# A mixture-of-experts encoder block: rows dealt over blocks of eight partitions, and another order at both ends of the expert loop

**Trace summary.** The page is one execution under the profiler, slowest core; times in us unless marked ns, Lnnn a source line. Parts: engine busy times, 40 slices in busy tenths (PEclk is TensorE's granted clock), DMA queues, the critical chain, the costliest instruction groups (busy, mean ns, idle before and its releaser), DMA issues.

```text
span 1021.2 us, 17370 instructions
## 1 busy us (share of the span) xinstructions
PE 953.6 (93%) x6750; PEld 421.5 (41%) x6750; DVE 373.6 (37%) x953; ACT 235.1 (23%) x470; POOL 134.3 (13%) x152
## 2 busy tenths in 40 slices
PE   7999999979999879999999998998999998998676
PEld 4444488744456433334333333333333333332132
DVE  1057895394463842212211221211121211211487
ACT  1224712362232011112111111111111111121013
POOL 3000411010000201111211111111111111110000
PEclk9999999988999979999999999998999999998798
DMA  8014213026005758999999999999999999999882
GB/s 292 1 41 166 81 43 125 1 85 255 1 2 186 300 228 316 407 393 409 408 400 415 399 396 390 383 395 376 383 396 388 384 392 396 379 395 416 325 336 89
DMA packets 60809, 285.15 MB, mean 279 GB/s; under 512 B 9920, under 2 KB 20416, under 8 KB 33888
## 3 DMA queue, kind: packets, MB, share of 16 engines
q1 hardware_dynamic: 46656, 250.90, 62.1%
q0 software_dynamic: 14112, 33.68, 8.5%
HBM read 271.96 MB, written 29.36 MB: 295 GB/s over the span
## 4 chain that ended last, share of the span: by engine, by line
PE 68%; DMA 15%; DVE 12%; issue 2%; ACT 1%; SPq 1%; DVEq 0%; POOLq 0%; ACTq 0%
PE ps L1816 27%; PE ps L1839 13%; DMA arena<-in_w_e_up 10%; PE ps L1670 6%; PE ps L1503 5%; PE ps L1588 4%; PE ps L1804 4%; DMA arena<-y_rows 4%; DVE arena L1021 2%; DVE top L1019 2%; DVE arena L1362 1%; DMA arena<-in_w_in 1%; PE ps L1719 1%; PE ps L1650 1%; PE ps L1640 1%
## 5 line engine op out<-in xcount | busy, mean ns | idle before, releaser
L1816 PE MATMUL ps<-arena 128*32 128x512 f32 x3072 | 354.6, 615 | 16.3 <-DMA arena<-in_w_e_up 16.2
L683 ACT ACTIVATE arena<-ps 128x512 f32<-128x512 f32 (+5 forms) x260 | 139.5, 575 | 304.1 <-PE ps L1839 147.5
L1816 PEld LDWEIGHTS ps<-arena 128*32 128x32 f32 x3072 | 96.9, 113 | 232.5 <-issue 214.4
L1839 PE MATMUL ps<-arena 128*32 128x512 f32 x1536 | 173.6, 592 | 0.0
L1310 DVE SCALAR_TENSOR_TENSOR arena<-ps,slot_v,arena 128x256 f32<-128x256 f32 x48 | 23.2, 484 | 317.9 <-ACT arena L882 317.9
L654 POOL DMA_INDIRECT y_rows<-arena,idx_s x48 | 48.9, 1018 | 484.2 <-DVE arena L1317 484.2
L1839 PEld LDWEIGHTS ps<-arena 128*32 128x32 f32 x1536 | 49.3, 110 | 114.2 <-issue 114.1
L882 ACT ACTIVATE arena<-ps 128x256 f32<-128x256 f32 x48 | 18.4, 384 | 327.7 <-PE ps L1816 327.7
L1503 PE MATMUL ps<-arena 128*128 128x512 f32 x176 | 78.7, 604 | 2.6 <-DMA arena<-in_w_in 2.6
L1317 DVE COPY arena<-ps 128x512 f32<-128x512 f32 x48 | 33.2, 692 | 119.1 <-PE ps L1839 119.1
L1804 PEld LDWEIGHTS ps<-ident,arena 128*128 128x128 f32 x384 | 47.1, 195 | 45.3 <-issue 38.3
(11 more groups left out here) (267 smaller groups left out, 718.0 us busy)
## 6 DMA issues: line engine op xcount, KB each, us to landing
arena<-in_w_e_gate SPq DMA_DIRECT2D x64, 1024.0 KB, 9.8
arena<-in_w_e_up SPq DMA_DIRECT2D x64, 1024.0 KB, 21.4
arena<-in_w_e_down SPq DMA_DIRECT2D x64, 1024.0 KB, 22.0
arena<-y_rows SPq DMA_DIRECT2D x12, 1024.0 KB, 17.4
arena<-in_w_in SPq DMA_DIRECT2D x8, 1024.0 KB, 5.1
arena<-in_w_out SPq DMA_DIRECT2D x2, 2048.0 KB, 9.5
arena<-y_rows SPq DMA_DIRECT2D x8, 512.0 KB, 7.8
arena<-in_x SPq DMA_DIRECT2D x4, 512.0 KB, 5.2
```

The source lines that it names most:

```text
L683: return a.activation(o, i, ACT.Copy)
L1816: last = m(ps[c * QUAD:(c + 1) * QUAD, 2 + i2(r), :], xgT[:, i2(r), k * P + c * QUAD:k * P + (c + 1) * QUAD], w[:, :, k], start=k == 0, st ...
L1839: last = m(ps[c * QUAD:(c + 1) * QUAD, 5 + half, :], heT_x[:, i2(r), k * P + c * QUAD:k * P + (c + 1) * QUAD], w[:, k, half * 512:(half + ...
```

**Starting point.**

| what | us |
|---|---|
| median of 3 runs | 1023.94 (1023.52 to 1024.27) |
| the profiled execution | 1022.96 |
| its span in the trace | 1021.2 |
| TensorE busy | 953.6 (93% of the span) |
| VectorE busy | 373.6 (37%) |
| ScalarE busy | 235.1 (23%) |
| GpSimd busy | 134.3 (13%) |
| DMA queue of the direct transfers, busy share of 16 engines | 62.1% (250.90 MB) |
| DMA queue of gathers and scatters | 8.5% (33.68 MB) |

**Computes.**

```python
def moe_ffn(x, ...):                      # t: (512, 1024) float32
    scores = sigmoid(t @ w_router)
    ...                                   # 4 of 8 groups, then 8 experts of 64 for each token
    gates = zeros((T, 64)).at[tokens, e_idx].set(w)
    def expert(acc, (wg, wu, wd, g)):     # wg, wu: (1024, 256), wd: (256, 1024)
        h = silu(t @ wg) * (t @ wu)
        return acc + g[:, None] * (h @ wd)
    routed = scan(expert, 0, all 64 experts)
    shared = (silu(t @ w_s_gate) * (t @ w_s_up)) @ w_s_down
    return routed + shared
h = layer_norm(ALPHA * h + moe_ffn(h), ln2_g, ln2_b)
```

**Change tried.**

- Slot numbers are no longer compared with a row that counts 0, 1, 2, ... along the partitions. In `slot_own`, partition 8b + i of the 96 has the number b + 12i; in `slot_tail`, partition 8b + i of the 32 has the number j + 3b + 12i for the j-th of three rounds. A token's n-th place in an expert so goes to block n mod 12 of eight partitions, where before it went to partition n.
- The rows of ln2 are read during the routing, before the load of expert 7; before, they were read in the last body. The late shared expert's down weights are read later than before.
- The first body: the gate and up product of round 0 comes before its slots; the slots of round 3 are worked out inside the gate and up product of round 1 (`ahead`); both tiles' `shared_y` follow each other.
- The last body: VectorE adds one or two early pairs a round, where before it added three, two and one; the pairs (2, 0) and (2, 2) are added behind the last body, and `late_m` for tile 2 is awaited later.
- The end: rows k = 5 of tiles 2 and 3 are summed by TensorE in PSUM, no longer by VectorE; the centred values go to places of their own (`z_at`); the adds stand in another order.

```diff
@@ -152,6 +152,7 @@
                    (0, 6): 12288 + 2048, (1, 6): 12288 + 4096, (2, 6): 18432, (3, 6): 18432 + 2048}
         ROW_AT = {(0, 4): 4096, (1, 4): 4096 + 1024, (2, 4): 38144 + 2048, (3, 4): 0,
                   (0, 5): 6144 + 4096, (1, 5): 6144 + 5120, (2, 5): 12288, (3, 5): 12288 + 1024}
+        z_at = [at(start, DM) for start in (28672, 6144 + 2048, 28672, 6144)]
         ws_gu_2 = at(22528, 2, KD, DE)
         ws_dn_2 = at(22528 + 4096, 2, DM)
         hT_2 = at(42240, 2, KD, P)
@@ -163,7 +164,8 @@
         lower = sb("lower", [P, P])
         dist = sb("dist", [P, SEQ])
         keep = sb("keep", [P, SEQ])
-        slot_id = sb("slot_id", [P, P])
+        slot_own = sb("slot_own", [P, CAP])
+        slot_tail = sb("slot_tail", [P, 3, QUAD])
         tok_id = sb("tok_id", [P, NT])
         norm_row = sb("norm_row", [P, DV])
         bias_row = sb("bias_row", [P, NE])
@@ -450,6 +452,9 @@
             load_gate_up(expert(0, 2), 2)
             load_down(expert(0, 2), 2)
 
+            sp.wait_ge(S["sh_y"], 2 * AHEAD)
+            sp.dma_start(ln2_g, ln2_g_in[0:1, :].broadcast_to([P, DM])).then_inc(S["ld_ln2"], 16)
+            sp.dma_start(ln2_b, ln2_b_in[0:1, :].broadcast_to([P, DM])).then_inc(S["ld_ln2"], 16)
             sp.wait_ge(S["meta_v"], 1)
             load_gate_up(expert(0, 7), 4)
             load_down(expert(0, 7), 4)
@@ -516,20 +521,18 @@
                 loads_of(n)
             loads_of(n_end, last=True)
             i_end = sp.snap(n_end * ROUNDS)
-            sp.dma_start(ws_dn_2, w_s_down[0].rearrange("(p k) n -> p k n", k=2)).then_inc(S["ld_sdn"], 16)
             sp.wait_ge(S["early_v"], 1)
             load_rows(2, 0)
-            sp.wait_ge(S["early_v"], 2)
-            load_rows(2, 2)
             sp.wait_ge(S["gu_m"], 4 * i_end + 20)
             load_rows(3, 0)
             load_rows(3, 2)
+            sp.wait_ge(S["early_v"], 2)
+            load_rows(2, 2)
 
             one_more = sp.snap(n_end * 32 + 16)
             sp.wait_ge(Y_ST[1], one_more)
             sp.wait_ge(Y_ST[2], one_more)
-            sp.dma_start(ln2_g, ln2_g_in[0:1, :].broadcast_to([P, DM])).then_inc(S["ld_ln2"], 16)
-            sp.dma_start(ln2_b, ln2_b_in[0:1, :].broadcast_to([P, DM])).then_inc(S["ld_ln2"], 16)
+            sp.dma_start(ws_dn_2, w_s_down[0].rearrange("(p k) n -> p k n", k=2)).then_inc(S["ld_sdn"], 16)
 
             stored = sp.snap(n_end * 32 + 32)
             sp.wait_ge(Y_ST[0], stored)
@@ -595,7 +598,11 @@
                             pattern=[[1, NG], [-1, NG]], channel_multiplier=0)
             g.iota(dist[:], pattern=[[-1, SEQ]], base=SEQ - P, channel_multiplier=1,
                    allow_small_or_imprecise_dtypes=True)
-            g.iota(slot_id[:], pattern=[[1, P]], base=0, channel_multiplier=0, allow_small_or_imprecise_dtypes=True)
+
+            g.iota(slot_own[:].rearrange("p (b i) -> p b i", i=8), pattern=[[1, CAP // 8], [CAP // 8, 8]], base=0,
+                   channel_multiplier=0, allow_small_or_imprecise_dtypes=True)
+            g.iota(slot_tail[:].rearrange("p j (b i) -> p j b i", i=8), pattern=[[1, 3], [3, QUAD // 8], [CAP // 8, 8]],
+                   base=0, channel_multiplier=0, allow_small_or_imprecise_dtypes=True)
             g.iota(tok_id[:], pattern=[[P, NT]], base=0, channel_multiplier=1, allow_small_or_imprecise_dtypes=True)
             g.memset(keep[:].rearrange("p (c s) -> p c s", s=CHUNK)[:, :, 0:1], 0.0).then_inc(S["consts"], 1)
 
@@ -1280,10 +1287,10 @@
                 if not early:
                     dve.wait_ge(S["idxm"], i - 1)
                 q, j = r // 3, r % 3
-                v.tensor_tensor(place[:, i2(r), :, 0:CAP], slot_id[:, 0:CAP].unsqueeze(1).broadcast_to([P, NT, CAP]),
+                v.tensor_tensor(place[:, i2(r), :, 0:CAP], slot_own[:].unsqueeze(1).broadcast_to([P, NT, CAP]),
                                 item(e0 + (4 * q + j)).unsqueeze(2).broadcast_to([P, NT, CAP]), ALU.is_equal)
                 v.tensor_tensor(place[:, i2(r), :, CAP:P],
-                                slot_id[:, j * QUAD:(j + 1) * QUAD].unsqueeze(1).broadcast_to([P, NT, QUAD]),
+                                slot_tail[:, j].unsqueeze(1).broadcast_to([P, NT, QUAD]),
                                 item(e0 + (4 * q + 3)).unsqueeze(2).broadcast_to([P, NT, QUAD]), ALU.is_equal)\
                     .then_inc(S["place_v"], 1)
 
@@ -1318,6 +1325,8 @@
 
             def body(i0, n, e0, e_next, first=False, last=False):
                 if first:
+                    indices(0, 0)
+                    placed(2, 2, 0)
                     hidden(0, 0, 0, True)
                     indices(1, 1)
                     placed(3, 3, 0)
@@ -1336,13 +1345,12 @@
                     hidden(i0 + r, r, n, first and r < 2)
                     y_half(i0 + (r - 1), (r + 5) % ROUNDS, n if r else n - 1)
                     if last and r == 3:
-                        for key in ((0, 0), (0, 2), (1, 0)):
-                            add_rows(*key)
+                        add_rows(0, 0)
                     if last and r == 4:
-                        for key in ((1, 2), (2, 0)):
-                            add_rows(*key)
+                        add_rows(0, 2)
+                        add_rows(1, 0)
                     if last and r == 5:
-                        add_rows(2, 2)
+                        add_rows(1, 2)
 
             def add_rows(t, k):
 
@@ -1375,10 +1383,10 @@
                 v.tensor_scalar(idx_p[:, i:i + 1], slot_v[:, i, 0:1], BIG, None, ALU.add).then_inc(S["pre_v"], 1)
 
             first_indices(0)
-            v.tensor_tensor(place_2[:, :, 0:CAP], slot_id[:, 0:CAP].unsqueeze(1).broadcast_to([P, NT, CAP]),
+            v.tensor_tensor(place_2[:, :, 0:CAP], slot_own[:].unsqueeze(1).broadcast_to([P, NT, CAP]),
                             item(2).unsqueeze(2).broadcast_to([P, NT, CAP]), ALU.is_equal)
             v.tensor_tensor(place_2[:, :, CAP:P],
-                            slot_id[:, 2 * QUAD:3 * QUAD].unsqueeze(1).broadcast_to([P, NT, QUAD]),
+                            slot_tail[:, 2].unsqueeze(1).broadcast_to([P, NT, QUAD]),
                             item(3).unsqueeze(2).broadcast_to([P, NT, QUAD]), ALU.is_equal).then_inc(S["place2_v"], 1)
 
             first_indices(1)
@@ -1393,19 +1401,16 @@
 
             dve.wait_ge(S["st_h"], 16 * NT)
             shared_y(0)
+            shared_y(1)
             for c in range(1, MAXC):
                 ins = positions(c)
             link(ins)
             link(v.tensor_copy(column(6), R[5]))
             link(v.tensor_tensor_scan(flat(R[7]), keep[:, 0:NT * NE], flat(chosen), 0.0, ALU.mult, ALU.add))
             link(v.tensor_scalar(column(5), R[7], -1.0, None, ALU.add))
-            shared_y(1)
             link(v.tensor_tensor(R[5], R[5], column(6), ALU.subtract))
             link(v.tensor_copy(column(7), R[5]))
             v.tensor_tensor(column(8), R[5], column(7), ALU.subtract).then_inc(S["meta_v"], 1)
-            indices(0, 0)
-            placed(2, 2, 0)
-
             dve.wait_ge(S["nch_ready"], 1)
             n_mid = dve.value_load(n_int[0:1, 0:1], min_val=BODIES - 2, max_val=BODIES * MAXC - 2)
             n_end = dve.snap(n_mid + 1)
@@ -1418,8 +1423,7 @@
             y_half(i0 + 5, 5, n_end)
 
 
-            dve.wait_ge(S["late_m"], 1)
-            link(v.scalar_tensor_tensor(acc[:, 2], acc[:, 2], ALPHA, y_in[2, 0][:, 0], ALU.mult, ALU.add))
+            add_rows(2, 0)
             add_rows(3, 0)
             add_rows(3, 2)
 
@@ -1445,7 +1449,7 @@
             def centred(t):
                 if t == 0:
                     dve.wait_ge(S["ld_ln2"], 32)
-                link(v.scalar_tensor_tensor(y_in[t, 0][:, 0], acc[:, t], nmean[:, t:t + 1], ln2_g, ALU.add, ALU.mult))
+                link(v.scalar_tensor_tensor(z_at[t], acc[:, t], nmean[:, t:t + 1], ln2_g, ALU.add, ALU.mult))
 
             def finished(t):
                 dve.wait_ge(S["sq2_a"], 2 * t + 2)
@@ -1453,27 +1457,28 @@
                 dve.wait_ge(S["rs2_v"], t + 1)
                 for half in range(2):
                     cols = slice(half * 512, (half + 1) * 512)
-                    v.scalar_tensor_tensor(acc[:, t, cols], y_in[t, 0][:, 0, cols], rs[:, t:t + 1], ln2_b[:, cols],
+                    v.scalar_tensor_tensor(acc[:, t, cols], z_at[t][:, cols], rs[:, t:t + 1], ln2_b[:, cols],
                                            ALU.mult, ALU.add).then_inc(S["fin_h"], 1)
 
+            add_rows(2, 2)
+            late_h(2)
+            dve.wait_ge(S["late_m"], 1)
+            link(v.scalar_tensor_tensor(acc[:, 2], acc[:, 2], ALPHA, y_in[2, 0][:, 0], ALU.mult, ALU.add))
             add_rows(0, 4)
             add_rows(1, 4)
-            late_h(2)
-            add_rows(2, 4)
-            add_rows(3, 4)
             add_rows(0, 5)
+            late_h(3)
+            add_rows(1, 5)
             add_rows(0, 6)
             less_mean(0)
             centred(0)
-            add_rows(1, 5)
-            late_h(3)
```

(24 more changed lines are left out.)

**Effect.** The edit saved 0.85% of the run time.

| | before | changed |
|---|---|---|
| median of 5 runs, us | 1024.13 (1023.52 to 1026.78) | 1014.97 (1010.93 to 1017.22) |
| span of the profiled execution, us | 1021.2 | 1009.2 |

The ratio is 0.9915, 95% interval 0.9887 to 0.9943: 8.7 us faster (0.0085 x 1024.13), between 5.8 and 11.6 us; the medians lie 9.2 us apart. The profiled execution of the changed kernel is the fastest of its five (1010.93 us), so its trace shows somewhat more gain than the median has. TensorE's mean granted clock is 0.975 of full speed in it, against 0.965.

The account below looks back on a forecast made before the run. The prediction took the weight stream to bound the expert loop. It summed 14 us from dealing the rows, 3 us at the head and 9 us in the last body to 26 us, so 998 us, range 984 to 1012 us.

Parts of the forecast that it names:

- the direction: Whole kernel: it gets faster, chance 0.91, against 0.03 for within 0.2% and 0.06 for slower.
- The weight stream bounds the loop: Expert loop: the weight stream is the limit; with TensorE never waiting, the DMA engines are fully busy at 406 GB/s.
- The dealing gives 3 us a body, 14 us in all: Expert loop: if engines serve blocks of eight partitions, dealt rows bring back the missing DMA share, 3 us a body, 14 us.
- What the loop could give back: Expert loop: waits and slower products lose at most about 5.9 us a body, 24 to 29 us over the loop.
- the missing 0.03 of DMA share: Later loop body: mean DMA share is 0.97; the rest comes back if engines are tied to blocks, 2.3 us of 76.4 us.
- The head, 3 us: Before the first expert product: shared sums come sooner and slots are not awaited, 4 us, partly swallowed by weights, so 3 us.
- The last body and the end, 9 us: Last body: fewer VectorE sums, norm rows moved, two sums on TensorE give 9 us; y-row read-back then bounds the end.
- The slower kernel that was named as the strongest way out: Loop: rows reach engines by partition modulo a small number, dealt rows crowd some, costing 3 us a body: 1032 us.

**Why the prediction was wrong: the direction held, the loop's term did not.**

**The main cause of the measured outcome.** The change made the kernel 8.7 us faster (1024.13 to 1014.97 us in medians, ratio 0.9915), and all of it comes from the order of the work at the two ends of the loop. With only the order changed and the slot numbers as of old the kernel took 1012.59 us, 10.5 us less than the one before beside it; with only the slot numbers changed it took 1023.68 us, 1.4 us more, an interval that holds zero. The order of the first body alone gave 5.3 us, that of the last body and the end alone 6.2 us.

**The weight stream bounds the loop: right, but through the fullest engines and not through the sum of the bytes.** The changed kernel's TensorE still waits 16.7 us for gate and up weights in six waits. With half of each reloaded down weight left out the waits vanished and the kernel took 978.79 us. But they also vanished with every byte kept, when the rows were dealt over groups of four partitions.

**The dealing gives 3 us a body, 14 us in all: wrong, this is the step that failed.** The prediction took a DMA engine to serve one block of eight neighbouring partitions. It named this as a condition, and yet put the term into the sum at its full size, with no row of the trace that showed the unit. Alone, the dealing over blocks of eight gave nothing (1.4 us more, within noise), and the DMA share of a body stayed at 0.96 to 0.97. The idea of uneven engines was right, the unit was not. Dealing the same rows over groups of four partitions, with nothing else changed from the kernel before, took 992.19 us, 30 us less, with no wait for weights left.

An arithmetic that fits all three placements supposes that an engine serves two separate groups of four, that both groups are of the same kind (both the first half of a block of eight, or both the second), and that both lie among the first 64 partitions or both among the last 64. With 64 rows in the 96 own places, numbers along the partitions fill the first 64, so eight engines have 8 rows in each gather and scatter. Dealing over blocks of eight puts five or six rows in each block, always in its first places: the first group of four is full and the second has one or two, so eight engines have 8 rows again. With the share of the fourth expert, 64 / 3 = 21.3 rows, a round has 85.3 rows, and dealing over groups of four gives each of 16 engines 5.3. The traces name no engine, so which two groups belong together is not shown. The unevenness is: with the dealing over blocks of eight a load of weights completed its first eight of sixteen parts within 0.7 us and its ninth only 11.1 us behind the first, the last 15.0 us behind; with the dealing over groups of four all sixteen came within 2.4 us (medians from 500 to 900 us).

The Trainium skill, "DMA: Bandwidth & Descriptors", section "The descriptor swizzle", says of a 1 MiB transfer over 128 partitions that each engine writes two groups of four partitions 32 apart, engines 0 to 7 the first 64 partitions and engines 8 to 15 the rest. If that rule also holds for gathers and scatters that skip rows, an engine's two groups are of the same kind as supposed above, the dealing over eight gains nothing and the dealing over four does; the runs agree, 1023.68 against 992.19 us. The section "Specifications" of this page of the Trainium skill gives eight partitions per engine as a convention: read as eight neighbours, the measured 1023.68 us is against it; as a count it fits.

**What the loop could give back: the cap held, the part taken of it was too small.** The prediction capped the loop's loss at 24 to 29 us. The trace before has 16.2 us of waits for weights and 10.2 us by which the five products behind them exceed 7.07 us, 26.4 us in all. But the prediction then took the missing 0.03 of DMA share as what could be won, 2.3 us a body, rounded up with the clock to 3. With the dealing over groups of four the waits and the slow products behind them were gone, and the expert part, from the first product to the last down product, took 578.1 us instead of 607.2 us; 3.0 of these 29.1 us are a shorter wait for VectorE in the last body (5.4 instead of 8.5 us). A mean share of 0.97 does not show that a load has landed only when its last part has. The packets ran a little slower too: 0.327 us for 8192 bytes, against 0.317 us.

**The head, 3 us: right in mechanism, too small.** The new order at the head saves 4.4 us up to the first product, close to the 4 us that the prediction started from, and alone gave 5.3 us of time (3.4 to 7.4). The prediction held that the weight stream swallows a part. It does not: with the head's order alone the expert part took 605.3 us, before 607.2 us. By the kernel's code loads are released by products, so an earlier start shifts the stream as a whole.

**The last body and the end, 9 us: right in mechanism, too large.** TensorE's wait of 8.5 us for VectorE and the slow product behind it (9.81 us, now 7.07 us) are gone. With them the last body saves 12.0 us in the traces, and the last down product starts at 955.28 instead of 971.71 us. But TensorE now arrives ahead of the transfers, and the read-back of the y rows, which the prediction had named as the bound, takes back more than the 2.2 us that its sum set aside (8.5 + 2.7 against 9): from the start of that product to the end of the span it is 53.9 us instead of 49.5 us, 4.4 us more, with VectorE's waits for y rows at 7.6 instead of 0.8 us, the last scatter at 8.60 instead of 5.42 us and the last y rows at 17.91 instead of 7.45 us. With 2.75 MB of the late shared expert's weights left out the changed kernel took 1007.29 us, some 6 to 8 us less, and VectorE's waits for y rows fell to 0.2 us, so transfers bound this end. Alone, the order of last body and end gave 6.2 us (4.1 to 8.3). How much of this each of its parts gives (the norm rows, the sums spread out, the two sums on TensorE, the later down weights) is not shown.

**The sum.** Predicted 14 + 3 + 9 = 26 us; measured by parts 0 + 5.3 + 6.2 = 11.5 us, and 8.7 us (5.8 to 11.6) in the whole. The predicted 998 us and its range, 984 to 1012 us, lie below the measured 1014.97 us, and 14 of the 17 us of distance are the dealing's term. The slower kernel that was named as the strongest way out, 1032 us with rows crowded on some engines, did not come. By the arithmetic above the rows stayed crowded, on other engines, as much as before. The figure does not follow from the prediction's own terms either: 3 us a body lost, with 3 and 9 us still won at the ends, gives some 1026 us.

**What to carry to other kernels.**

When gathers and scatters that skip rows share the DMA engines with a stream that bounds the kernel, spread the rows evenly over groups of four partitions and not of eight, and look at the fullest engine: a mean share of 0.97 hid 26 us in this loop. The times at which the sixteen parts of one load complete show such unevenness where the mean does not. Before an uneven load is taken as the cause of a missing share, check the assumed unit with one cheap run that changes only the placement. Time that is won on a compute engine just ahead of a drain of transfers is worth only what the transfers let through (here 12.0 us won, 4.4 us given back), whereas time won ahead of a stream whose loads are released by that engine came through whole in this kernel.

**What the runs showed of the hardware.**

A wait of TensorE can cost more than itself, as what follows may run slower. In the changed kernel a wait of 1.02 us left the next 64 matmuls at 7.07 us, a wait of 4.54 us made them 9.38 us:

```profile
540.50 7.07 PE L1824 MATMUL ps<-arena 128*32 128x512 f32 x64 [1.02 <-DMA arena<-in_w_e_up]
```

```profile
616.20 9.38 PE L1824 MATMUL ps<-arena 128*32 128x512 f32 x64 [4.54 <-DMA arena<-in_w_e_up]
```

The stretches of the same two products, with the granted clock third from the end:

```profile
540.50:547.50 7.00, 7.00 (x68) 2.21 (x72) 0.39 (x3) 0.00 (x0) 1.22 (x2) 1.00 1.01 414
616.20:625.60 9.40, 9.40 (x68) 2.52 (x72) 0.00 (x0) 0.00 (x0) 0.00 (x0) 0.75 0.85 354
```

The first ran at 1.00, that is 2.4 GHz throughout; the second at 0.75 on average, so about half of it at 1.2 GHz (an estimate from the two levels). The slow-down does not follow the length of the last wait alone: in the same kernel a wait of 3.78 us was followed by 8.37 us and one of 3.26 us by 9.91 us, and the first expert product took 9.88 us behind two waits of 2.63 and 1.11 us with eight transposes between them.

Gathered and scattered rows cost the DMA engines no more for each byte than the weights: 4096 bytes took 0.159 us and 8192 bytes 0.327 us in the kernel before, 0.160 and 0.317 us with the rows dealt over groups of four (means of the packets from 500 to 900 us).
